# Laying out the S5 states one output ahead

## The diff under test

The layout of block `i + 1` moves into the slot of output `i`, behind that slot's split; it fills the place of `so5` that output `i - 1` has read. Columns 0 to 55 of the first block are copied in slot `OUT0 - 1`, once 55 steps of the scan are counted, and columns 56 to 71 in slot `OUT0`, once the scan has ended. PE waits for both parts ahead of the first output.

```diff
-            def states_lay(i):
+            def states_lay(i, k0=0):
 
                 if i == 0:
                     act.wait_ge(sem("scan_stepped"), 63)
                 wait(act, "y5_product", i * 2 - 2)
-                copy(so5[:, i % 2, :, :, :], st5[:, :, :, i * PB:i * PB + PB].rearrange("p k c g -> p c g k")).then_inc(sem("states_laid"), 1)
+                copy(so5[:, i % 2, :, :, k0:NK],
+                     st5[:, k0:NK, :, i * PB:i * PB + PB].rearrange("p k c g -> p c g k")).then_inc(sem("states_laid"), 1)
+
+            def states_lay_first():
+
+                act.wait_ge(sem("scan_stepped"), 55)
+                copy(so5[:, 0, :, :, 0:56], st5[:, 0:56, :, 0:PB].rearrange("p k c g -> p c g k")).then_inc(sem("first_laid"), 1)
...
-                if out_block(z) >= 0:
-                    states_lay(out_block(z))
+                if z == OUT0 - 1:
+                    states_lay_first()
+                if z == OUT0:
+                    states_lay(0, 56)
+                if 0 <= out_block(z) < 7:
+                    states_lay(out_block(z) + 1)
...
+                if i == 0:
+                    pe.wait_ge(*reach("first_laid", 1))
                 pe.wait_ge(*reach("states_laid", i + 1))
```

## The computation

```python
h = rms_norm(x)
proj = h @ w_in                        # [z | x,B,C | dt | u | gate_a | gate_b]
y_a = (Mamba-2 scan of z, x, B, C, dt) @ w_ssm_out
# S5: s[l] = a * s[l-1] + bbar @ u[l], complex, for each group
bu = einsum('blgc,gnc->blgn', u, bbar)
s = associative_scan(s5_combine, a, bu) + a_cumulative * s0
y = Re(einsum('blgn,gcn->blgc', s, c)) + d_skip * u
v1, v2 = split(gelu(y) @ w_glu)
y_b = v1 * sigmoid(v2)
x = x + rms_norm((sigmoid(gate_a) * y_a + sigmoid(gate_b) * y_b) @ w_out)
x = x + rms_norm(swiglu(rms_norm(x)))
```

## Where the time went without the edit

| what | value |
|---|---|
| median of three runs | 2481.93 us (2481.54 to 2483.7) |
| the profiled execution: its own time, its span | 2478.99 us, 2476.9 us |
| busy share of the span: PE, DVE, ACT | 99%, 66%, 45% |
| chunks of weights, all stages | 692 |
| the first block's 64 output matmuls (L2474), from 1192.53 us | 1.23 us |
| granted TensorE clock, 1188.8 to 1200, 1200 to 1210, 1210 to 1220 us | 1.00, 0.83, 1.00 |
| DVE busy in 1200 to 1210, 1220 to 1230, 1230 to 1240 us | 8.39, 9.02, 9.83 us |

### Its profile

How to read it: one execution, slowest core, us unless ns; L and a number is a source line. 1 busy time by engine, 2 the same in 40 slices (tenths; PEclk the granted TensorE clock), 3 DMA queues, 4 the chain that set the end, 5 groups by cost and what they waited for, 6 DMA issues and landing times.

```text
span 2476.9 us, 52305 instructions
## 1 busy us (share of the span) xinstructions
PE 2445.2 (99%) x20233; PEld 2396.6 (97%) x20233; DVE 1644.2 (66%) x3132; ACT 1119.5 (45%) x1704; POOL 13.5 (1%) x38
## 2 busy tenths in 40 slices
PE   9999999999999999999899999999999999999998
PEld 9999999999999989999899999999999999999998
DVE  7787878778787857789876655565555555544343
ACT  6554544546454534544563333453333333333333
POOL 1000000000000000000000000000000000000000
PEclk9999999999999999999999999999999999999999
DMA  7566766656676689555577766455555555565453
GB/s 216 173 206 178 216 186 186 204 170 201 183 216 185 188 189 233 156 157 163 154 220 207 203 194 212 152 175 163 166 162 162 161 168 169 165 198 164 158 161 123
DMA packets 664163, 448.46 MB, mean 181 GB/s; under 512 B 79288, under 2 KB 654024, under 8 KB 662880
## 3 DMA queue, kind: packets, MB, share of 16 engines
q1 hardware_dynamic: 639392, 435.03, 60.1%
q10 hardware_dynamic: 24608, 11.20, 1.8%
HBM read 409.35 MB, written 36.76 MB: 180 GB/s over the span
## 4 chain that ended last, share of the span: by engine, by line
PE 94%; DVE 2%; ACT 2%; DMA 1%; issue 1%; ACTq 0%; SPq 0%; POOL 0%; DVEq 0%; POOLq 0%
PE acc L2094 29%; PE acc L2095 28%; PE acc L2096 28%; PE side L2081 3%; PE side L2187 1%; PE side L2271 1%; ACT w_hi L827 1%; PE side L2259 1%; ACT so L827 1%; DVE w_lo L1346 0%; PE side L2435 0%; PE side L2104 0%; PE side L2474 0%; PE side L2458 0%; DMA raw<-in_w_ssm_out_dram 0%
## 5 line engine op out<-in xcount | busy, mean ns | idle before, releaser
L1346 DVE TENSOR_TENSOR w_lo<-raw,w_hi 128x1024 fp32r<-128x1024 f32 (+2 forms) x692 | 830.4, 1208 | 606.0 <-ACT w_hi L827 603.2
L827 ACT ACTIVATE w_hi<-raw 128x1024 fp32r<-128x1024 f32 (+2 forms) x692 | 716.9, 1045 | 1000.1 <-PE acc L2096 958.1
L2094 PE MATMUL acc<-h_hi,w_hi 128*128 128x288 f32 x3472 | 1035.5, 298 | 0.0
L2096 PE MATMUL acc<-h_hi,w_lo 128*128 128x288 f32 x3472 | 1024.8, 295 | 0.0
L2095 PE MATMUL acc<-h_lo,w_hi 128*128 128x288 f32 x3472 | 1024.7, 295 | 0.0
L2094 PEld LDWEIGHTS acc<-h_hi,w_hi 128*128 128x128 f32 x3472 | 652.5, 188 | 6.9 <-issue 3.3
L2095 PEld LDWEIGHTS acc<-h_lo,w_hi 128*128 128x128 f32 x3472 | 653.0, 188 | 2.8
L2096 PEld LDWEIGHTS acc<-h_hi,w_lo 128*128 128x128 f32 x3472 | 652.4, 188 | 0.0
L2096 PE MATMUL acc<-f_hi,w_lo 128*128 128x288 f32 x704 | 207.9, 295 | 0.0
L2095 PE MATMUL acc<-f_lo,w_hi 128*128 128x288 f32 x704 | 207.8, 295 | 0.0
L2094 PE MATMUL acc<-f_hi,w_hi 128*128 128x288 f32 x704 | 207.7, 295 | 0.0
(11 more groups left out here) (374 smaller groups left out, 2671.4 us busy)
## 6 DMA issues: line engine op xcount, KB each, us to landing
raw<-in_w_in_dram SPq DMA_DIRECT2D x512, 256.0 KB, 3.5
raw<-in_w_ffn_up_dram SPq DMA_DIRECT2D x352, 256.0 KB, 3.4
raw<-in_w_ffn_down_dram SPq DMA_DIRECT2D x160, 256.0 KB, 2.9
raw<-in_w_ssm_out_dram SPq DMA_DIRECT2D x128, 256.0 KB, 4.5
raw<-in_w_glu_dram SPq DMA_DIRECT2D x128, 256.0 KB, 3.7
h<-in_state_ssm_dram SPq DMA_DIRECT2D x64, 256.0 KB, 4.8
out_ssm_sample_dram<-h SPq DMA_DIRECT2D x64, 256.0 KB, 3.3
raw<-in_w_out_dram SPq DMA_DIRECT2D x64, 256.0 KB, 3.1
```

Source lines behind the costliest of these rows:

```text
L827: copy = lambda out, in_, **k: nc.scalar.activation(out, in_, ACT.Copy, **k)
L1346: tt(w_lo[:, slot, 0:n], raw[:, slot, 0:n], w_hi[:, slot, 0:n].bitcast(F32), ALU.subtract).then_inc(lo_ready, 1)
L2094: mm(o_, wh, xh[:, kt, :], start=first and i == 0, stop=False)
L2096: done = mm(o_, wl, xh[:, kt, :], start=False, stop=last and i == n - 1)
```

## On the chip

The edit hardly moved the run time (-0.23%).

The changed kernel takes 2475.24 us (median of 20 runs, 2471.77 to 2480.05) against 2481.27 us for the kernel before (20 runs, 2478.79 to 2484.5). The ratio is 0.9977, 95% interval 0.9971 to 0.9984: faster by 0.23%, about 5.7 us by the ratio (the medians lie 6.0 apart). The profiled execution took 2474.68 us with a span of 2472.6 us.

What follows compares the result with a forecast made beforehand. Bound by TensorE working through weight chunks, interrupted by the S5 outputs. Ten slots 11 us sooner, less later weights about 1.5 us late, net about 9.5 us: 2472.5 us, range 2468 to 2478.

Steps and rivals of the forecast that it cites:

- the 9.5 that were to be saved: Forecast net gain of the whole kernel: ten slots 11 us sooner, less later weights about 1.5 us late.
- The copies' waits leave the path: Ahead of the eight S5 outputs, TensorE's waits for ScalarE's state copies (9.9 and 1.3 us) go, 11.2 us in all.
- VectorE is the next limit: In the output slots VectorE needs 5.98 us against TensorE's 4.42; third output waits about 0.4 us, sixth about 2.6.
- The ten slots of one weight chunk each, in which the eight outputs run, take about 45 us, 11 less than before: Around the S5 outputs, TensorE finishes ten slots in about 45 us instead of 56.0, 11 sooner.
- One later slot's weights about 1.5 us late, because VectorE is behind with final states and GELU: After the outputs, VectorE, further behind, meets final states and GELU; one later slot's weights come about 1.5 us late.
- ScalarE's program order: Experiments' rival for the late wait (4.08 us): a GELU square waiting for its DMA stands ahead of weight splits; no chance given.
- the DMA engines as such were full: Experiments' rival for the late weights: 16 DMA engines full, whoever issues; waits of 2 to 4 us stay; no chance given.

## Looking back

### Why the range held, and which step was wrong

The time came out inside the forecast range and on the forecast side, but about 4 us short of the 9.5 that were to be saved. The main cause of what was measured: TensorE no longer waits 11.2 us for ScalarE's copies of the states, which shortens the eight outputs by 10.55 us, and 6.5 of that are lost again, most of it some 35 us later, because the weight loads stand behind the S5 outputs' own stores and loads in SyncE's queue, which could not move up with TensorE. That the range held owes something to its width and to luck: it reached down to a gain of 4 us, and so had room for a loss some 5 us above the 1.5 that were forecast, from an owner that the forecast did not name.

- **The copies' waits leave the path.** Right. All eight are gone. With the first block alone laid out in one piece again, its wait of 1.30 us came back and the outputs took 45.67 us in place of 44.29; by subtraction the other blocks carry the rest.
- **VectorE is the next limit.** Right, in place and nearly in size: 0.4 and 2.6 us were forecast ahead of the third and sixth outputs, 0.42 and 2.18 measured, each ending 0.1 us behind VectorE's matrices. Its period in such slots stayed at 5.97 us.
- **The ten slots of one weight chunk each, in which the eight outputs run, take about 45 us, 11 less than before.** Right: up to the end of the last output, a quarter of a slot before the end of the ten, 10.55 us were saved (44.29 against 54.84). Of that, 8.6 are waits (11.2 less 2.6); the other 2 are restarts and a stretch at half clock that the kernel before had and this execution had not. Part of this is luck: in three of six executions with the same two waits the clock fell behind the second, which cost 1.5 us.
- **One later slot's weights about 1.5 us late, because VectorE is behind with final states and GELU.** This is the step that failed, in its size and in its owner. VectorE's part is there and small: one wait of 0.35 us. The large one is 4.08 us at the twenty-first slot counted from the first output's, with matmuls at half clock behind it, and belongs to SyncE. That queue issues eight stores (6.5 to 7.5 us), two weight chunks and four loads (2.2 to 2.5 us) for each of the last three quarters of the outputs, in order; it needs 40 us from the second quarter's stores to the missing chunk whether TensorE is early or not (40.6 before, 40.0 after). It was already that full before the change, and showed nowhere: the chunk was ready 1.9 us ahead of TensorE. The forecast followed ScalarE, VectorE and TensorE slot by slot, and not the queue that feeds them.

Two runs show the owner. With the same stores and loads issued by GpSimd, the wait was gone, the time from the last output to the first GLU activation fell from 70.15 to 64.23 us (63.62 before the change), and the kernel took 0.9955 of the time before (0.9938 to 0.9972). With only a quarter of the stores (six of each eight left out), still on SyncE, it took 0.9949 (0.9932 to 0.9966). In the first of these the stretch as a whole was 9.9 us shorter than before the change (44.29 + 64.23 against 54.84 + 63.62): about the 9.5 of the forecast, once SyncE's queue carried weights alone.

The rivals: ScalarE's program order, with a GELU square waiting 6.99 us for its DMA ahead of the weight split, looks like the cause in the trace. But the missing chunk had landed only 0.1 us before ScalarE came to it. With that square moved behind the split, by one slot and by two, ScalarE waited 6.66 and 7.23 us for the weight chunk itself, and the times (0.9967 and 0.9972) cannot be told from the change's 0.9977. That the DMA engines as such were full is ruled out as the cause by the run on GpSimd, in which they were 0.94 busy over 24 us (0.78 in the change) while no chunk came late. The interval of that run touches the change's (0.9972 against 0.9971), so the reading there rests on the trace as much as on the time. What remains beside the late issue is a slow landing: the missing chunk's second load took 9.8 us to land in the change, 9.1 before it and 9.3 with a quarter of the stores, but 7.1 with the trip on GpSimd. With a quarter of the stores the wait went although the landing stayed slow, so the earlier issue (4.7 us) is enough by itself; why the landing is slow is open.

On this point the Trainium skill, in "DMA: Bandwidth & Descriptors", section "Issuing engines are not separate DMA queues", says that DMAs started by ScalarE, SyncE or GpSimd run on the same 16 DMA engines and interleave there, and that issuing from several only saves the sequencer's time for starting a DMA, which it calls usually small relative to the DMA itself. The trace agrees with the first part: in the run with GpSimd the profile counts both queues on the same 16 engines (59.6% of their time over the span for SyncE's, 0.8% for GpSimd's). Here the saved time is not small, since 7.5 us of issue in order stand ahead of a chunk that is wanted at once.

### What to carry to other kernels

Before removing a wait of the busiest engine, follow what it will ask for next back to the queue that issues it, and compare how far each of these chains moves: an in-order DMA queue that mixes bulk loads with a data-dependent round trip has a pace of its own, and its slack shows in no list of waits. Look for the spare time of each input at the consumer (here 1.9 us against a shift of 10), not only for the waits that exist. And where an engine waits for one DMA ahead of other work, check whether the other work's input was there: the wait that the view names may hide a second one behind it.

### What the runs showed of the hardware

- The issue of one and the same kind of store has no fixed price on SyncE: in the changed kernel eight stores of 72 KB took 4.04 us of SyncE's time in the first quarter of the outputs and 7.5 in the third and fourth, against 4.5 on GpSimd's queue. How busy the DMA engines were does not order these times (busy share 0.86 during the first, 0.63 and 0.86 during the third and fourth), and what slows the later ones is open.
- A weight load issued right behind the outputs' last stores and loads took 9 to 10 us to land (in the changed kernel issued at 1258.57 us, landed at 1268.35; 9.1 us in the kernel before) where the median in that stretch was about 5.
- A fall of the clock to half cost 1.5 us here: two executions with the same waits of 0.42 and 2.17 us took 44.29 and 45.79 us over the eight outputs, one at full clock (granted 1.00) and one at half (0.50 for some 2 us), with matmuls 0.24 us apart behind the longer wait instead of 0.13. The same wait was followed by a fall in three of the six executions that had it, so one profile does not price such a wait.
